# Output projections of blocks 1 to 3 as half tiles inside the second half's attention, their sums kept in DRAM

### Which function is being tuned?

```
h   = x @ W_in                                  # columns: q | k | v | u | z
A   = dilated attention, 8 heads of 64, (window, dilation) in (128,1), (512,4), (2048,16), causal
B   = gelu(u) * (W_s[g] (lower 128x128) @ LN(gelu(z)) + b[g])      # in chunks of 128 tokens
mix = concat(A, B) @ W_o                        # 1024 x 1024
x   = LN1(alpha*x + mix)
x   = LN2(alpha*x + W_down(gelu(causal_conv3(x W_a)) * (x W_b)))   # 1024 -> 2816 -> 1024
x   = LN3(alpha*x + sigmoid(x W_g + b_g) * (p W_p))
# x: (8, 4096, 1024) f32
```

### Which lines change?

The output projections of blocks 1, 2 and 3 leave the up stages. They are cut into 24 half tiles (128 tokens by 512 columns, 8 matmuls each), and TensorE does one of them after groups 86, 88, 91, ... 152. The weights (woa, eight tiles) and x (xh, three half tiles) are loaded by SyncE ahead of them, behind the values of the second head pair; VectorE adds alpha*x and the product and leaves the row sums in xsum; SyncE stores the sums to DRAM in x1_halves and loads the half tile two further on. The values of the third and fourth head pair are issued from the same loop. Blocks 1 to 3 then load the sums in place of x. The weights of the gate are loaded once and stay for blocks 0 to 2; later the output weights replace them one by one as the last gate tile of a block has used them. Block 0's output projection uses woa. The rest of the diff moves the spatial products behind other projections in the first stage, lets VectorE finish chunks sooner there for the first four blocks, moves the copy of the first x2 transpose to group 0 of the up stage, and merges some semaphores.

```
...
     vscr = nc.dram_tensor("vscr", [S, 512], BF16).ap()
+    x1h_d = nc.dram_tensor("x1_halves", [NHU, 128, 512], F32).ap()
...
+    woa = [sb("woa%d" % i, [128, D], BF16, 189 * KB + 2 * KB * i) for i in range(8)]
+    xh = [sb("xh%d" % i, [128, 512], F32, off) for i, off in enumerate((148 * KB, 184 * KB + 512, 186 * KB + 512))]
+    xsum = sb("xsum", [128, 3, 4, 2], F32, 223 * KB + 128)
...
+    HALF_AT = {NHALF + 10 + 66 * n // (NHU - 1): n for n in range(NHU)}
+    assert max(HALF_AT) == LAST + 4
+
+    def half_tile(n):
+
+        return 1 + n // 8, n // 2 % 4, n % 2
+
+    def early(w):
+        return 1 <= w <= 3
+
+    def nth_wo(w):
+
+        assert not early(w)
+        return 0 if w == 0 else w - 3
+
     def wo_round(w):
-        return 0 if w <= 1 else 2 * (w - 1)
+        return 2 * (w - 4) + 1
 
     def gate_round(w):
-        return 2 * min(w, NW - 2) + 1
+        return 0 if w <= 2 else 2 * (min(w, NW - 2) - 2)
...
             if what == "uz":
                 x_wait(t8)
+                if chunks[0] is not None:
+                    spatial(chunks[0])
                 for c in range(4):
                     project(("u", t8, c))
-                    if chunks[c] is not None:
-                        spatial(chunks[c])
+                    if c == 1 and chunks[1] is not None:
+                        spatial(chunks[1])
+                    if c == 3 and chunks[2] is not None:
+                        spatial(chunks[2])
                 for c in range(4):
                     project(("z", t8, c))
+                    if c == 0 and chunks[3] is not None:
+                        spatial(chunks[3])
             else:
...
-                spatial(chunks[3])
                 for c in range(8):
                     project(("qk", t8, c))
+                    if c == 0:
+                        spatial(chunks[3])
...
-                if hf == 0:
+                if hf == 0 and w:
                     pe.wait_ge(s_wog[k], 16 * (wo_round(w) + 1))
                 ins = pe.matmul(ps[:, bank + hf, :], lhsT=CC[:, k, 128 * i:128 * (i + 1)],
-                                rhs=wog[k][:, 512 * hf:512 * (hf + 1)], start=(k == 0), stop=(k == 7))
+                                rhs=(wog if w else woa)[k][:, 512 * hf:512 * (hf + 1)], start=(k == 0), stop=(k == 7))
             if hf:
                 ins.then_inc(s_wo, 1)
+
+        def wo_half(n):
+            w, tt, hf = half_tile(n)
+            i = 4 * w + tt
+            if n == 0:
+                pe.wait_ge(s_norm, 16)
+            else:
+                pe.wait_ge(s_xa, n)
+            for k in range(8):
+                if n == 0 and k == 0:
+                    pe.wait_ge(s_woa, 16 * 8)
+                ins = pe.matmul(ps[:, 7, :], lhsT=CC[:, k, 128 * i:128 * (i + 1)],
+                                rhs=woa[k][:, 512 * hf:512 * (hf + 1)], start=(k == 0), stop=(k == 7))
+            ins.then_inc(s_wh, 1)
...
+            if q in HALF_AT:
+                wo_half(HALF_AT[q])
             if q in EARLY_WO:
                 tt, hf = EARLY_WO[q]
                 if hf == 0:
                     if tt == 0:
                         pe.wait_ge(s_norm, 28)
+                        pe.wait_ge(s_xa, NHU)
...
-            for hf in range(2):
-                for k in range(8):
-                    if hf == 0:
-                        pe.wait_ge(s_wog[k], 16 * (gate_round(w) + 1))
-                    ins = pe.matmul(ps[:, bank + hf, :], lhsT=CC[:, k, 128 * i:128 * (i + 1)],
-                                    rhs=wog[k][:, 512 * hf:512 * (hf + 1)], start=(k == 0), stop=(k == 7))
+            by_weight = tt == 3 and 2 <= w < NW - 2
+            for n in range(16):
+                hf, k = (n % 2, n // 2) if by_weight else (n // 8, n % 8)
+                if hf == 0:
+                    pe.wait_ge(s_wog[k], 16 * (gate_round(w) + 1))
+                ins = pe.matmul(ps[:, bank + hf, :], lhsT=CC[:, k, 128 * i:128 * (i + 1)],
+                                rhs=wog[k][:, 512 * hf:512 * (hf + 1)], start=(k == 0), stop=(k == 7))
+                if by_weight and hf == 1 and k < 7:
+                    ins.then_inc(s_wgu, 1)
             ins.then_inc(s_gp, 1)
...
                 if w < NW - 1:
-                    if f in WO:
+                    if f in WO and not early(w + 1):
                         tt = WO.index(f)
                         if tt:
-                            pe.wait_ge(s_x1a, 4 * (w + 1) + tt)
+                            pe.wait_ge(s_x1a, 4 * nth_wo(w + 1) + tt)
                         elif w:
                             pe.wait_ge(s_gb, 4 * w)
                         wo(w + 1, tt, 4)
...
             if w < NW - 1:
-                pe.wait_ge(s_x1a, 4 * (w + 2))
+                if not early(w + 1):
+                    pe.wait_ge(s_x1a, 4 * nth_wo(w + 1) + 4)
+                elif w:
+                    pe.wait_ge(s_gb, 4 * w)
                 pe.wait_ge(s_ct1, 4 * (w + 2))
...
-                if w and f - 1 in TR2:
+                if w and f == 0:
+                    copy_T(w - 1, 0, s_tr2, s_ct2, 6)
+                if w and f - 1 in TR2[1:]:
                     copy_T(w - 1, TR2.index(f - 1), s_tr2, s_ct2, 6)
...
+            if t8 < 4:
+                z_out(i)
+                z_affine(i + 2)
+                z_out(i + 1)
+                z_affine(i + 3)
+                z_out(i + 2)
+                z_out(i + 3)
+                continue
             z_affine(i + 2)
...
+        def add_half(n):
+            w, tt, hf = half_tile(n)
+            dve.wait_ge(s_xh[n % 3], 16 * (n // 3 + 1))
+            dve.wait_ge(s_wh, n + 1)
+            dve.scalar_tensor_tensor(out=xh[n % 3][:], in0=xh[n % 3][:], scalar=ALPHA, in1=ps[:, 7, :], op0=ALU.mult,
+                                     op1=ALU.add, accum_out=xsum[:, w - 1, tt, hf:hf + 1]).then_inc(s_xa, 1)
...
+            if q - 2 in HALF_AT:
+                add_half(HALF_AT[q - 2])
...
+            if ln == 0 and early(w):
+                pool.wait_ge(s_xa, NHU)
+                ln_wait(pool, 0, w - 1, tt)
+                n = pc.up(pool.tensor_tensor(out=mvr[:, 0, tt, 3:4], in0=xsum[:, w - 1, tt, 0:1], in1=xsum[:, w - 1, tt, 1:2],
+                                             op=ALU.add))
+                pool.wait_ge(pc.sem, n)
+            elif ln == 0:
+                pool.wait_ge(s_x1a, 4 * nth_wo(w) + tt + 1)
...
         load_values(1, 0)
-        for hp in range(1, 4):
-            sp.wait_ge(s_acc, 4 * (3 + hp))
-            load_values(1, hp)
+        sp.wait_ge(s_acc, 16)
+        load_values(1, 1)
+
+        def load_half(n):
+            w, tt, hf = half_tile(n)
+            i = 4 * w + tt
+            if n >= 3:
+                sp.wait_ge(s_xst[n % 3], 16 * (n // 3))
+            sp.dma_start(out=xh[n % 3][:], in_=x_d[128 * i:128 * (i + 1), 512 * hf:512 * (hf + 1)]).then_inc(s_xh[n % 3], 16)
+
+        sp.wait_ge(s_tpw, 16 * 8)
+        for k in range(8):
+            sp.dma_start(out=woa[k][:], in_=tape[k]).then_inc(s_woa, 16)
+        for n in range(3):
+            load_half(n)
+        at = {n: q for q, n in HALF_AT.items()}
+        values_due = [(q, WIN[q]) for q in WIN if WIN[q] in (19, 23)]
+        for n in range(NHU):
+            while values_due and values_due[0][0] < at[n]:
+                win = values_due.pop(0)[1]
+                sp.wait_ge(s_acc, win + 1)
+                load_values(1, (win + 1) // 4 - 3)
+            sp.wait_ge(s_xa, n + 1)
+            sp.dma_start(out=x1h_d[n], in_=xh[n % 3][:]).then_inc(s_xst[n % 3], 16)
+            if 1 <= n and n + 2 < NHU:
+                load_half(n + 2)
+        assert not values_due
...
         def load_x(w, tt):
             i = 4 * w + tt
+            if early(w):
+                sp.dma_start(out=x1s[w % 2][:, tt, :].rearrange("p (a b) -> p a b", a=2),
+                             in_=x1h_d[2 * (i - 4):2 * (i - 4) + 2].rearrange("a p b -> p a b")).then_inc(s_x[w % 2][tt], 16)
+                return
             sp.dma_start(out=x1s[w % 2][:, tt, :], in_=x_d[128 * i:128 * (i + 1), :]).then_inc(s_x[w % 2][tt], 16)
...
-        def load_wo():
+        def load_wo(w):
             for k in range(8):
+                if k < 7:
+                    sp.wait_ge(s_wgu, 7 * (w - 3) + k + 1)
+                else:
+                    sp.wait_ge(s_gp, 4 * w)
                 sp.dma_start(out=wog[k][:], in_=tape[k]).then_inc(s_wog[k], 16)
...
         sp.wait_ge(s_acc, 28)
-        for i in range(4):
-            sp.wait_ge(s_tape[i], 16 * (NCHUNK // 4))
-        load_wo()
+        for i in range(2):
+            sp.wait_ge(s_tape[i], 16 * (NCHUNK // 2 - 4))
         load_x(0, 0)
...
+        for i in range(3):
+            sp.wait_ge(s_xst[i], 16 * NHU // 3)
         for k in range(2):
-            sp.dma_start(out=wple[k][:], in_=tape[82 + k]).then_inc(s_wple[k], 16)
+            sp.dma_start(out=wple[k][:], in_=tape[82 + k]).then_inc(s_wple, 16)
         sp.wait_ge(s_norm, 32)
         for m in range(NR):
```

(61 more changed lines are left out.)

### What did one profiled run look like?

One profiled execution on the slowest core, in us unless ns is written; L12 is line 12 of the kernel. 1 busy time (PEld: TensorE's weight loads), 2 busy tenths in 40 slices (PEclk: granted clock), 3 DMA queues, 4 the chain that ended last, 5 costly groups with the idle time before them and its releaser, 6 DMA issues.

```text
span 1951.6 us, 36832 instructions; the slowest of 8 cores (1915.3 to 1951.6 us)
## 1 busy us (share of the span) xinstructions
PE 1781.3 (91%) x11848; PEld 861.8 (44%) x11848; DVE 1140.5 (58%) x1510; ACT 853.9 (44%) x1544; POOL 226.9 (12%) x475
## 2 busy tenths in 40 slices
PE   5889999798777799999999999999999999999993
PEld 2334444344444444444444444444444444444441
DVE  4764455455455547377478468557638737737735
ACT  4422234344677555165255345435425515525522
POOL 2421111011011100001001101010110100100001
PEclk9999999898688999999999999999999999999997
DMA  9764252665767463846746657665575584674551
GB/s 277 123 98 66 44 117 56 103 109 68 140 108 154 140 217 97 270 130 191 239 153 211 184 183 212 191 197 195 158 236 155 179 271 128 196 246 130 165 173 43
DMA packets 207863, 310.00 MB, mean 159 GB/s; under 512 B 78208, under 2 KB 90880, under 8 KB 206208
## 3 DMA queue, kind: packets, MB, share of 16 engines
q1 hardware_dynamic: 195456, 273.20, 45.7%
q0 software_dynamic: 11392, 32.35, 11.6%
q10 hardware_dynamic: 832, 2.10, 0.4%
HBM read 318.55 MB, written 43.38 MB: 185 GB/s over the span
## 4 chain that ended last, share of the span: by engine, by line
PE 72%; DVE 7%; issue 6%; SPq 5%; ACT 5%; DMA 4%; POOL 0%; DVEq 0%; ACTq 0%; POOLq 0%
PE ps L699 24%; PE ps L710 15%; PE ps L449 8%; PE ps L675 5%; PE ps L631 5%; PE ps L445 4%; PE ps L664 2%; PE ps L534 2%; SPq L1457 2%; DMA wog<-tape 2%; PE ps L554 1%; PE ps L595 1%; PE ps L575 1%; DMA stage<-xT 1%; SPq L1449 1%
## 5 line engine op out<-in xcount | busy, mean ns | idle before, releaser
L699 PE MATMUL ps<-CC,ring 128*128 128x512 bf16 x2816 | 631.1, 380 | 7.2 <-DVE gT L1260 3.4
L699 PEld LDWEIGHTS ps<-CC,ring 128*128 128x128 bf16 x2816 | 274.9, 98 | 333.7 <-issue 16.9
L710 PE MATMUL ps<-ring,gT 128*128 128x512 bf16 x1408 | 306.3, 379 | 0.0
L964 ACT ACTIVATE cacc<-cacc 128x512 f32<-128x512 f32 x176 | 111.1, 631 | 305.2 <-DVE cacc L1243 305.2
L1240 DVE SCALAR_TENSOR_TENSOR cacc<-abuf,cwb,cacc 128x512 f32<-128x512 f32 x176 | 131.8, 749 | 142.0 <-ACT cacc L957 141.5
L710 PEld LDWEIGHTS ps<-ring,gT 128*128 128x128 bf16 x1408 | 137.4, 98 | 166.3 <-issue 1.8
L875 ACT ACTIVATE junk<-x,mvr 128x1024 bf16<-128x1024 f32 x96 | 109.6, 1142 | 206.2 <-POOL mvr L1357 206.2
L954 ACT COPY abuf<-ps 128x512 f32<-128x512 f32 x176 | 102.7, 584 | 163.5 <-PE ps L699 163.5
L899 ACT ACTIVATE PT<-ps 128x1024 bf16<-128x1024 f32 (+1 forms) x124 | 122.8, 1013 | 105.6 <-PE ps L534 105.2
L1260 DVE TENSOR_TENSOR gT<-cacc,ps 128x512 bf16<-128x512 f32 x176 | 120.3, 683 | 72.9 <-ACT cacc L964 72.9
L1189 DVE SCALAR_TENSOR_TENSOR x<-x,ps 128x1024 f32<-128x1024 f32 x32 | 37.8, 1218 | 183.8 <-PE ps L710 183.8
(11 more groups left out here) (136 smaller groups left out, 2033.0 us busy)
## 6 DMA issues: line engine op xcount, KB each, us to landing
ring<-tape SPq DMA_DIRECT2D x648, 256.0 KB, 3.7
wog<-tape SPq DMA_DIRECT2D x112, 256.0 KB, 5.0
tape<-wch POOLq DMA_DIRECT2D x84, 256.0 KB, 18.1
x<-x SPq DMA_DIRECT2D x32, 512.0 KB, 4.6
out<-x SPq DMA_DIRECT2D x32, 512.0 KB, 4.0
stage<-xT SPq DMA_DIRECT2D x14, 512.0 KB, 10.5
vscr<-vst SPq DMA_DIRECT2D x32, 128.0 KB, 2.4
VBa<-vscr SPq DMA_DIRECT2D x8, 512.0 KB, 11.5
```

The source lines that it names most:

```text
L699: ins = pe.matmul(ps[:, 2 * half + f % 2, :], lhsT=ring[m % NR][:, 128 * kc:128 * (kc + 1)], rhs=CC[:, kc, 512 * w:512 * (w + 1)], start=( ...
L710: ins = pe.matmul(ps[:, down_bank(tt) + hf, :], lhsT=gT[:, f, 128 * tt:128 * (tt + 1)], rhs=ring[m % NR][:, 512 * hf:512 * (hf + 1)], star ...
```

### What were the times without the change?

| what | value |
|---|---|
| median of 3 runs | 1962.32 us |
| all runs | 1962.32, 1953.48, 2167.1 us |
| profiled execution, its own time | 1953.17 us |
| its span (slowest core, core 5) | 1951.6 us |
| spans of the cores | 1915.3 to 1951.6 us |
| mean granted TensorE clock of the cores | 0.961 to 0.974 |
| busy share PE / PEld / DVE / ACT / POOL | 91% / 44% / 58% / 44% / 12% |
| chain that ended last, by engine | PE 72%, DVE 7%, issue 6%, SP's queue 5%, ACT 5%, DMA 4% |

### Faster or slower?

New time over old: 1.0219, so slower.

| | kernel before | changed kernel |
|---|---|---|
| undisturbed runs | 1953.2 to 1962.3 us | 1996.0 to 2005.0 us |
| ratio, 95% interval | 1 | 1.0219 [1.0186, 1.0253] |
| profiled execution, its own time | 1953.17 us | 1999.93 us |
| spans of the cores | 1915.3 to 1951.6 us | 1967.5 to 1998.1 us |

A run is undisturbed when neither die took longer than the other at a lower clock; only such runs are compared. The change made the kernel slower by 2.2%, some 43 us. The forecast was 1976 us, between 1942 and 2014.

What follows compares the result with a forecast made beforehand. The prediction took TensorE to bound the blocks, neither TensorE nor ScalarE to be full in the attention, and SyncE's order to be the new cost: 1960 - 54 + 10 + 60 = about 1976 us, between 1942 and 2014.

Steps and rivals of the forecast that it cites:

- Taking the matmuls out of the blocks gives back their whole time and 4 us of weight waits: Blocks 1 to 3: 192 output matmuls, all on TensorE's path, give back 42 us, and waits on reloaded weights 4 us.
- SyncE's queue stops the attention three times: Second half's attention: TensorE stops some 32 us for output weights, VectorE about 20 us twice for x; +72 us.
- The half tiles' matmuls cost 10 us net in the attention: Attention: 42 us of moved matmuls partly fill idle TensorE, and denser work may get more clock; 10 us net.
- the stops swallow 12 us of holes that TensorE had anyway: Attention: the stops absorb some 12 us of TensorE holes that value loads already cause, so +72 becomes +60 us.
- The first stage gains 8 us: First stage: its new order removes some of the short TensorE waits; 8 us allowed as gain.

### Why the time came out above the forecast

**The main cause.** The 24 half tiles depend on loads of weights and x that SyncE issues behind gathers of values, and those gathers hold SyncE's queue for 28 to 35 us each time (all cores). TensorE stood 29.7 us for the weights and VectorE 53.8 us for x on the slowest core, 25.8 and 50.8 us by the median of the cores, and the second half's attention took 280 us in place of 191. What makes the gathers so slow is that GpSimd sends 10 or 11 weight conversions on the same DMA engines at the same event. With nothing altered but those conversions, spread two or three to a window, the waits fell to 13.9 and 23.8 us and the kernel took 1948.7 us, 0.998 of the kernel before. With nothing altered but SyncE's order (weights and x first, values in pieces) it took 1.004 of it, and with both 1926.2 us, 0.987. So the stops are the difference between a gain of 1.3% and a loss of 2.2%, but for some 7 us that spreading the conversions gained in the first half's attention, where the kernel before might gain too. The Trainium skill says in "DMA: Bandwidth & Descriptors", section "Queues, rings and completion order", that each DMA engine takes turns between the queues with work for it, a whole packet at a time. This case's trace agrees in the turns: from 579 to 594 us, with both queues at work, each moved 251 of the packets that the profile counts, GpSimd's 2.05 MB in them and SyncE's gather 0.06 MB.

**Taking the matmuls out of the blocks gives back their whole time and 4 us of weight waits: wrong, and this is the step that failed.** The forecast took TensorE for the blocks' only limit, as it was busy 111.6 of 113 us in block 0, and booked 42 + 4 us. The blocks gave 3.5 + 18.6 = 22 us. Of these, 16 came in blocks 0 to 2, where the moved matmuls had stood (435.3 us before, 419.5 after, medians added block by block). The other 6 came in blocks 3 to 7, from which nothing was moved; there TensorE's waits on ScalarE's copies and on reloaded weights, 0.9 and 0.5 us a block, are gone.

Where the rest of the 42 us went can be read from the slowest cores. Busy us of blocks 0 to 2, up to block 2's addition ahead of LN2, before and then after (PE, PEld, DVE, ACT, POOL; clock, DMA share, GB/s):

```profile
680.00:1115.00 435.00, 423.46 (x2019) 199.47 (x2020) 264.15 (x329) 195.46 (x418) 35.99 (x88) 0.99 0.60 189
```
```profile
743.00:1166.00 423.00, 393.95 (x1824) 184.69 (x1825) 249.67 (x304) 194.56 (x419) 45.84 (x100) 0.96 0.57 176
```

TensorE stood idle for 11.5 us there before and for 29.1 after, so 17.5 us turned into waits. Its busy time fell by 29.5 us and not by 42, so the matmuls that stayed took some 12.5 us longer, at a granted clock of 0.96 in place of 0.99. 12 us were left as gain on these cores. The waits in the same stretches, before and then after:

```profile
PE ps L664 <- DVE x L1153: 6.5, 7, 3.8
...
PE ps L699 <- DVE gT L1260: 0.4, 1, 0.4
```
```profile
PE ps L715 <- DVE x L1222: 16.9, 9, 3.9
PE ps L753 <- DVE gT L1338: 6.0, 2, 3.0
PE ps L753 <- DMA ring<-tape: 3.8, 1, 3.8
```

TensorE waits for LN1's second pass on VectorE (6.5, then 16.9 us) and for the product at the end of the conv chain (0.4, then 6.0 us). A busy share of 98% said that TensorE was nearly always at work, not that nothing else was nearly as long. The clock fell behind such waits. Around the one on the product in block 1 of the changed kernel, the same columns:

```profile
961.00:968.00 7.00, 3.85 (x18) 1.40 (x15) 4.50 (x5) 5.28 (x13) 3.49 (x7) 1.00 0.61 154
968.80:975.60 6.80, 5.63 (x19) 2.92 (x17) 6.47 (x8) 4.08 (x9) 3.39 (x6) 0.50 0.59 205
```

The granted clock was 1.00 in the stretch with the wait and 0.50, the lower of its two levels, just behind. With 36 us of the same projections' matmuls left out of the old kernel, and their weights, waits and additions kept, the blocks gave back only 6.7 us; there some 10 us of waits stood at the matmuls that were left.

**SyncE's queue stops the attention three times: right in place, and only in part in mechanism.** The stop on the weights was put at 32 us and was 29.7. The two on x were put at 20 each and were 28.1 and 25.7. The forecast had the third half tile due 21 us after the third pair's values started and landing 42 us after. It landed after 40, but VectorE wanted it after 12 already. In the fourth pair 17.2 of the 25.7 us were for a half tile issued ahead of the values, which took 25.6 us to land; that a load issued in time could be late was not foreseen, nor were the conversions.

**The half tiles' matmuls cost 10 us net in the attention, and the stops swallow 12 us of holes that TensorE had anyway: the two together were put at -2 us and came to +13.** The attention rose by 89.6 us, of which 77 are stops. No run tells the two terms apart. Attention less stops is 202.4 us against 190.8 by the medians, and between 3 and 15 us above it in the three kernels with fewer stops, so about 10 us for 42 us of matmuls is borne out and the 12 us of holes are not seen. Where the half tiles ran without a stop the granted clock was 0.93 of full speed, against 0.78 over the same stage before.

**The first stage gains 8 us: right in kind, too small.** It gained 13.3 us; the new order alone in the old kernel gained 15.5. The wait behind most of it, TensorE's on VectorE before it may overwrite a bank of spatial products, was 12.2 us on the slowest core.

In sum: forecast -54 + 10 + 60 = +16 us. By the median of the cores it was -13.3 - 22.1 + 89.6 = +54 us, and +43 us for the slowest core by the ratio. The missing gain of the blocks is 24 us of the difference, and the longer stops with the holes that stayed some 20; the first stage gave 5 back. The measured time lies inside the stated range, but a change of 16 us was forecast and some 43 us came.

### What carries over to other kernels?

A busy share near 100% bounds a stage from one side only: before booking a removal in full, look for the next chain in that stage, here VectorE's conv and LN steps beside a 98% busy TensorE, and count what the new waits do to the clock; at most 16 of 42 us came back. Filler work for an engine that is idle a quarter of the time can be cheap in itself, here 3 to 15 us for 42, but its loads must not stand behind long gathers in the same issue queue: put them first, cut the gathers in pieces, and see what else is released by the same event. The old kernel had the same burst and the same gathers, which held the queue for 24 to 35 us; the change added the work that had to wait for that queue.

### What did the runs show of the hardware?

The time for which a gather of 256-byte rows holds SyncE's queue depends on what another queue does at the moment: one head pair's values took 28 to 35 us beside a burst of 10 or 11 conversions and 13 to 25 us beside two or three at a time. SyncE issues nothing meanwhile: the 24 us of one transfer in its queue are 24 us in which a load that takes half a microsecond to issue waits. A load issued in time is late as well: beside the burst half tiles of x took 15 to 26 us to land, against 3.6 us in the median.

Beside the burst the two queues moved packet for packet, 251 each in 15 us, whatever the packets held: 8 KB in GpSimd's, 256 bytes in SyncE's. Alone, SyncE's moved 3529 of its small packets in 5 us.

Waits of 2 to 4 us cost TensorE twice in the blocks, once for themselves and once for the lower clock behind them. The same 2816 matmuls of the up stages, before and then in the changed kernel, whose blocks have the longer waits (busy us, mean ns):

```profile
L699 PE MATMUL ps<-CC,ring 128*128 128x512 bf16 x2816 | 631.1, 380 | 7.2 <-DVE gT L1260 3.4
```
```profile
L753 PE MATMUL ps<-CC,ring 128*128 128x512 bf16 x2816 | 643.6, 386 | 17.6 <-DVE gT L1338 9.4
```

Denser work went with a higher clock in the attention. The granted clock was 0.78 from 470 to 630 us before, with TensorE busy 115.5 of 160 us, and 0.93 from 530 to 569 us after, busy all of 39 us. In the stretch of 500 to 550 us, which holds the first stop, it was 0.65, with TensorE busy 20.3 of 50 us.

The same code differs between cores and executions in this stage: the old kernel's attention took 182 to 209 us on its eight cores, and with only matmuls of later blocks left out 186 to 211 us. Differences of 10 us there are not read as an effect.
